# A two-layer hybrid decoder step on one core: page numbers read per head, states loaded over three tiles, the end of the last head reordered

## The diff under test

The 32 page numbers, all read into registers of SyncE ahead of the first head, are read two per tile in tiles 2 to 5 of each head, eight per head. The states of a head, issued in one block of 8 loads between heads (and ahead of the page numbers for head 0), are issued at tiles 1, 2 and 3 of their own head, three, three and two of them, each block behind that tile's weight load. In the last head, ScalarE makes 11 of the y_hi slices ahead of the Silu of tile 9 instead of 14, and the weight split that came right after that Silu comes behind all 16 slices; VectorE makes 7 of the y_lo slices ahead of the last gating product instead of 14. The update of the last head's states (16 operations of VectorE) is spread over the first four tiles of O0, for which the squares of that stage get another buffer; their store moves one pair of tiles back. The Silu table is asked for ahead of tile 8's wait in every head. At the end of O0, the split for tile A0 comes ahead of the last square and of the last two slices. The norm product of layer 1, placed at slice 12 of tile G1, comes behind that tile.

```diff
--- before.py
+++ after.py
@@ -249,7 +249,7 @@
         S1["vst"] = RS[:, 0:2 * DH].rearrange("p (a d) -> p a d", a=2)
         S1["gd"] = S1["pt"].rearrange("p a b -> p (a b)")[0:48, 0:160]
         cosT, sinT = S1["c1"][:, C1_COS:C1_COS + TA], S1["c1"][:, C1_SIN:C1_SIN + TA]
-        SQ = S0["ptdt"][:, 0:2 * TA].rearrange("p (a b) -> p a b", a=2)
+        SQS = S0["vT"], S0["ptdt"][:, 0:2 * TA].rearrange("p (a b) -> p a b", a=2)
         YROW = FINAL[:, 0:8192].rearrange("p (s c) -> p s c", s=4)
         YSROW = FINAL[:, 8192:8192 + D]
 
@@ -464,7 +464,7 @@
                 nc.vector.tensor_tensor(HL[:, k], XY[:, k], HH[:, k].bitcast(F32), ALU.subtract
                                         ).then_inc(S["h_ready"], 1); own.done("h_ready")
 
-        def out_dve(dve, own, r, base):
+        def out_dve(dve, own, r, base, late=None):
 
             def empty(i, j):
                 t = Tile(base, j, i, 2)
@@ -475,13 +475,15 @@
 
             def add_squares(i, j):
                 dve.wait_ge(S["sq_made"], i * 2 + (16 * r + j + 1))
-                nc.vector.tensor_tensor(RS[:], RS[:], SQ[:, j], ALU.add).then_inc(S["sq_sum"], 1)
+                nc.vector.tensor_tensor(RS[:], RS[:], SQS[r][:, j], ALU.add).then_inc(S["sq_sum"], 1)
                 own.done("sq_sum")
             own.step(nc.vector.memset(RS[:], 0.0))
-            with own.turns(7, {"sq_sum": 2}) as i:
+            for i in range(7):
                 for j in range(2):
                     empty(i, j)
                     add_squares(i, j)
+                    if late is not None and i < 2:
+                        late(range(4 * i + 2 * j, 4 * i + 2 * j + 2))
             empty(7, 0)
             add_squares(7, 0)
             for k in range(12 if r == 0 else 0):
@@ -498,7 +500,7 @@
                 t = Tile(base, j, i, 2)
                 act.wait_ge(proj_read[t.p], t.m + 1)
                 act.wait_ge(S["sq_sum"], i * 2 + (16 * r + j + 1))
-                nc.scalar.activation(SQ[:, j], XY[:, 2 * i + j, :], ACT.Square).then_inc(S["sq_made"], 1)
+                nc.scalar.activation(SQS[r][:, j], XY[:, 2 * i + j, :], ACT.Square).then_inc(S["sq_made"], 1)
                 own.done("sq_made")
             with own.turns(7, {"w_hi": 2, "sq_made": 2}) as i:
                 for j in range(2):
@@ -510,11 +512,11 @@
                 for k in range(14):
                     act.wait_ge(S["k_read"], KT - 1 + k + 1)
                     xg_hi(act, own, k)
+                split_hi(act, own, Tile(base, 1, 7, 2).ahead(2))
             square(7, 1)
             if r == 0:
                 for k in range(14, KT):
                     xg_hi(act, own, k)
-                split_hi(act, own, Tile(base, 1, 7, 2).ahead(2))
 
         def out_pe(pe, r, base, h_need):
             with pe.Fori(0, 7) as i:
@@ -535,7 +537,7 @@
                                  ).then_inc(S[f"x_res{j}"], 16)
             for i in range(8):
                 body(i, i == 7)
-                if i == 2 and late is not None:
+                if i == 3 and late is not None:
                     late()
 
         def ring(u):
@@ -625,8 +627,8 @@
                 sp.dma_start(S0["gbc"][:, h], g_scr[h:h + 1, :].partition_broadcast(P)
                              ).then_inc(S["g_bc"], 16)
 
-            def load_states(h):
-                for b in range(NS):
+            def load_states(h, rows):
+                for b in rows:
                     sp.dma_start(S0["cb"][:, b].rearrange("p (c e) -> p c e", c=2),
                                  I["state_mlstm_c"][b, bass.ds(h, 1)].rearrange("o (c p) e -> p (o c) e", p=P)
                                  ).then_inc(S["c_in"], 16)
@@ -640,12 +642,22 @@
             def head(h, last):
                 for j in range(10):
                     load_ahead(sp, M_BASE, j, h, 10, at_head, last)
+                    if 1 <= j < 4:
+                        if h and j == 1:
+                            sp.wait_ge(S["c_out"], h * (16 * NS))
+                        load_states(h, ((), range(0, 3), range(3, 6), range(6, NS))[j])
                     if j < 8:
 
                         lo, n = j % 4 * P, P - (j % 4 == 3)
                         b = bass.ds(2 * h + j // 4, 1)
                         sp.dma_start(O["kvw_s"][b, lo:lo + n], I["cache_kv_win"][b, lo + 1:lo + 1 + n]
                                      ).then_inc(S["win_out"], 16)
+                    if 2 <= j < 6:
+                        if h == 0 and j == 2:
+                            sp.wait_ge(S["small_in"], 16 * 10)
+                        for x in range(8 * h + 2 * j - 4, 8 * h + 2 * j - 2):
+                            page_of.append(sp.value_load(PAGES[0:1, x:x + 1], min_val=0,
+                                                         max_val=I["cache_kv_sel"].shape[0] - 1))
                     if j == 7:
 
                         sp.wait_ge(S["m_vd"], h + 1)
@@ -668,12 +680,7 @@
                              ).then_inc(S["n_out"], 16)
                 if not last:
                     store_states(h)
-                    sp.wait_ge(S["c_out"], (h + 1) * (16 * NS))
-                    load_states(h + 1)
-            load_states(0)
-            sp.wait_ge(S["small_in"], 16 * 10)
-            page_of = [sp.value_load(PAGES[0:1, x:x + 1], min_val=0, max_val=I["cache_kv_sel"].shape[0] - 1)
-                       for x in range(NS * NPG)]
+            page_of = []
             for h in range(4):
                 head(h, h == 3)
 
@@ -944,9 +951,8 @@
 
 
             out_pe(pe, 0, O0_BASE, KT)
-            project(pe, Tile(G1_BASE, 0), 2 * KT, part=(0, 12))
+            project(pe, Tile(G1_BASE, 0), 2 * KT)
             norm_pe(pe, 1)
-            project(pe, Tile(G1_BASE, 0), 2 * KT, part=(12, KT))
             c1 = S1["c1"]
 
             def gates():
@@ -1301,6 +1307,7 @@
                     act.wait_ge(S["m_oy"], 2 * h + j + 1)
                     A(S0["qT"][:, j], XY[:, 8 + 2 * h + j, :], ACT.Square).then_inc(S["m_sq"], 1); own.done("m_sq")
                 t = Tile(M_BASE, 8, h, 10)
+                table(own, ACT.Silu)
                 act.wait_ge(S["proj_done"], t.n + 1)
                 A(halves(S0["kT"][:, 0]), ps2(t), ACT.Silu).then_inc(proj_read[t.p], 1); act.wait_ge(proj_read[t.p], t.m + 1)
                 split_hi(act, own, t.ahead(2))
@@ -1308,17 +1315,20 @@
                 act.wait_ge(S["m_var"], h + 1)
                 A(RS[:], RS[:], ACT.Sqrt).then_inc(S["m_sqrt"], 1); own.done("m_sqrt")
                 t = Tile(M_BASE, 9, h, 10)
-                table(own, ACT.Silu)
                 if h == 3:
                     act.wait_ge(S["m_yz"], 8)
                     act.wait_ge(S["pl_y"], 9)
-                    y_hi(act, own, 0, range(KT - 2))
+                    y_hi(act, own, 0, range(11))
+                table(own, ACT.Silu)
                 act.wait_ge(S["proj_done"], t.n + 1)
                 A(halves(S0["kT"][:, 1]), ps2(t), ACT.Silu).then_inc(proj_read[t.p], 1); act.wait_ge(proj_read[t.p], t.m + 1)
-                split_hi(act, own, t.ahead(2))
-
-            act.wait_ge(S["m_yz"], 10)
-            y_hi(act, own, 0, range(KT - 2, KT), O0_BASE)
+                if h < 3:
+                    split_hi(act, own, t.ahead(2))
+            y_hi(act, own, 0, range(11, KT - 2), O0_BASE)
+            for j in range(2):
+                act.wait_ge(S["m_yz"], 9 + j)
+                y_hi(act, own, 0, (KT - 2 + j,), O0_BASE)
+            split_hi(act, own, Tile(M_BASE, 9, 3, 10).ahead(2))
             out_act(act, own, 0, O0_BASE)
             act.wait_ge(proj_read[0], (G1_BASE + 1) // 2)
             act.wait_ge(proj_read[1], G1_BASE // 2)
@@ -1639,10 +1649,10 @@
                 dve.wait_ge(S["m_sq"], 2 * h + 2)
                 TT(qT[:, 0], qT[:, 0], qT[:, 1], ALU.add).then_inc(S["m_sqs"], 1); own.done("m_sqs")
 
-                def new_states():
+                def new_states(rows=range(NS)):
                     dve.wait_ge(S["c_sc"], 8 * h + 8)
                     dve.wait_ge(S["v_in"], h * 16 + 16)
-                    for b in range(NS):
+                    for b in rows:
                         for c in range(2):
                             STT(cb[:, b, c * HD:(c + 1) * HD], S0["vb"][:, b], KDW[:, c, b:b + 1],
                                 cb[:, b, c * HD:(c + 1) * HD], ALU.mult, ALU.add).then_inc(S["m_cn"], 1); own.done("m_cn")
@@ -1658,19 +1668,18 @@
                               ALU.mult, ALU.mult)
                 step(ins)
                 if h == 3:
-                    y_lo(dve, own, 0, range(KT - 2))
+                    y_lo(dve, own, 0, range(7))
                 t9 = Tile(M_BASE, 9, h, 10)
                 dve.wait_ge(proj_read[t9.p], t9.m + 1)
                 for j in range(2):
                     y = XY[:, bass.ds(8 + 2 * h + j, 1), :]
                     TT(y, y, kT[:, j:j + 1], ALU.mult).then_inc(S["m_yz"], 1); own.done("m_yz")
                 if h == 3:
-                    y_lo(dve, own, 0, range(KT - 2, KT))
```

(4 more changed lines are left out.)

## The program it belongs to

```python
h = rmsnorm(x, norm_g)                                  # layer 0
proj = jnp.einsum('btd,de->bte', h, w_in)               # u, z_p, q, k, v, o, z_m, gates
...
hcell = hcell * jax.nn.sigmoid(o.astype(f32)).reshape(shp)
hcell = hcell * lax.rsqrt(jnp.mean(hcell * hcell, axis=-1, keepdims=True) + EPS)
y_m = (hcell.reshape(B, T, M_W) * mh_norm_g.astype(f32)).astype(x.dtype) * jax.nn.silu(z_m)
y = jnp.einsum('bte,ed->btd', jnp.concatenate([y_pool, y_m], axis=-1), w_out)
return x + y.astype(x.dtype), new_pool, c1, n1, m1
...
c_new = dec[..., None, None] * c + jnp.einsum('bsh,bshd,bshe->bhde', ws, k, v)   # state of each sample and head
...
h = rmsnorm(x, norm_g)                                  # layer 1
proj = jnp.einsum('btd,de->bte', h, w_in)
...
rows = cache_kv_sel[page_table[...]]                    # pages of the past, gathered by number
```

## The kernel as it stood

| | before |
|---|---|
| median of 3 runs | 2286.8 us (2285.0 to 2291.83) |
| profiled execution | 2283.63 us, span 2281.9 us |
| TensorE busy, share of span | 2152.8 us, 94% |
| VectorE, ScalarE, GpSimd busy | 38%, 31%, 33% |
| mean granted TensorE clock | 0.981 |
| matmuls of TensorE in 25 us, all busy, at clock 1.00 (325 to 350 us) | 210 |
| chain that ended last: L366 matmuls, "issue", L344 GpSimd | 33%, 32%, 15% |

### Its profile

One profiled execution on the slowest core, in us unless ns is written; L12 is line 12 of the kernel. 1 busy time (PEld: TensorE's weight loads), 2 busy tenths in 40 slices (PEclk: granted clock), 3 DMA queues, 4 the chain that ended last, 5 costly groups with the idle time before them and its releaser, 6 DMA issues.

```text
span 2281.9 us, 43898 instructions
## 1 busy us (share of the span) xinstructions
PE 2152.8 (94%) x17957; PEld 2042.5 (90%) x17957; DVE 874.5 (38%) x1820; ACT 718.6 (31%) x998; POOL 757.6 (33%) x588
## 2 busy tenths in 40 slices
PE   3899969999999989999999999999999999999995
PEld 3899969999999989999988998899889998889995
DVE  6412203315033342115346632664346533663114
ACT  4322113324233342224224422342224322353221
POOL 1244422442434333444431243114331333113440
PEclk7999989999999999999999999999999999999998
DMA  6223354645637423546544345343634344324431
GB/s 224 82 79 80 107 159 130 171 139 125 203 94 208 130 81 98 149 114 209 144 107 130 85 126 139 85 134 94 164 100 116 94 131 119 109 78 117 115 101 77
DMA packets 453109, 282.11 MB, mean 124 GB/s; under 512 B 17112, under 2 KB 445720, under 8 KB 450611
## 3 DMA queue, kind: packets, MB, share of 16 engines
q1 hardware_dynamic: 452939, 279.71, 43.6%
HBM read 250.86 MB, written 45.99 MB: 130 GB/s over the span
## 4 chain that ended last, share of the span: by engine, by line
PE 45%; issue 32%; POOL 15%; DVE 6%; ACT 1%; POOLq 0%; DVEq 0%; ACTq 0%
PE ps L366 33%; POOL w_lo L344 15%; PE ps L1087 3%; PE ps L1182 2%; PE ps L1159 2%; PE ps L1186 1%; PE ps L986 1%; PE ps L1121 1%; PE ps L1011 1%; DVE scratch L1799 1%; PE ps L1190 1%; DVE scratch L1788 1%; DVE xy L1944 1%; DVE scratch L1790 0%; PE ps L997 0%
## 5 line engine op out<-in xcount | busy, mean ns | idle before, releaser
L344 POOL TENSOR_TENSOR w_lo<-w_raw,w_hi 128x512 fp32r<-128x512 f32 x584 | 757.4, 1328 | 1473.1 <-ACT w_hi L328 1144.3
L366 PE MATMUL ps<-h_hi,w_hi 128*128 128x260 f32 x4672 | 973.4, 290 | 50.4 <-POOL w_lo L344 25.1
L366 PE MATMUL ps<-h_hi,w_lo 128*128 128x260 f32 x4672 | 943.7, 284 | 0.0
L366 PE MATMUL ps<-h_lo,w_hi 128*128 128x260 f32 x4672 | 942.2, 283 | 0.0
L366 PEld LDWEIGHTS ps<-h_hi,w_hi 128*128 128x128 f32 x4672 | 727.4, 190 | 76.9 <-issue 34.5
L366 PEld LDWEIGHTS ps<-h_hi,w_lo 128*128 128x128 f32 x4672 | 722.6, 189 | 0.0
L366 PEld LDWEIGHTS ps<-h_lo,w_hi 128*128 128x128 f32 x4672 | 721.9, 189 | 0.0
L328 ACT ACTIVATE w_hi<-w_raw 128x2048 fp32r<-128x2048 f32 x134 | 256.7, 1916 | 120.2 <-PE ps L366 79.8
L473 DVE TENSOR_TENSOR xy<-ps,x_res 128x520 f32 (+1 forms) x32 | 22.4, 700 | 269.1 <-PE ps L366 268.7
L1386 ACT ACTIVATE scratch<-ps,scratch 128x128 f32<-128x128 f32 (+3 forms) x128 | 66.3, 523 | 133.5 <-DVE scratch L1827 133.0
L501 ACT ACTIVATE scratch<-xy 128x520 f32 (+1 forms) x32 | 20.4, 639 | 278.9 <-DVE xy L473 278.9
(11 more groups left out here) (326 smaller groups left out, 1800.6 us busy)
## 6 DMA issues: line engine op xcount, KB each, us to landing
w_raw<-in_w_in SPq DMA_DIRECT2D x114, 1024.0 KB, 5.7
w_raw<-in_w_out SPq DMA_DIRECT2D x32, 1024.0 KB, 6.1
scratch<-in_cache_kv_sel SPq DMA_DIRECT2D x256, 64.0 KB, 1.9
scratch<-in_cache_kv_win SPq DMA_DIRECT2D x128, 128.0 KB, 2.5
scratch<-in_cache_kv_cmp SPq DMA_DIRECT2D x256, 64.0 KB, 2.0
out_kvw_s<-in_cache_kv_win SPq DMA_DIRECT2D x24, 512.0 KB, 6.6
x_scratch<-xy SPq DMA_DIRECT2D x2, 4160.0 KB, 14.7
x_res<-x_scratch SPq DMA_DIRECT2D x32, 260.0 KB, 6.3
```

The costliest lines, as they stand in the source:

```text
L344: ins = nc.gpsimd.tensor_tensor(WL[:, t.p, k:k + 4], WR[:, t.p, k:k + 4], WH[:, t.p, k:k + 4].bitcast(F32), ALU.subtract)
L366: mm = nc.tensor.matmul(PS[:, bank + c, 0:HALF], lhsT=w[:, t.p, k, :], rhs=h[:, k, c * HALF:(c + 1) * HALF], start=(k == 0 and x == 0), st ...
```

## Expected

TensorE was taken to bound the kernel, with only its few gaps and the slower clock around them to win. Sum: 2286.8 - 20 - 9 = about 2258 us; predicted 2259 us, range 2252 to 2269.

## Timing with the edit

The edit saved 1.3% of the run time.

The changed kernel takes 2258.15 us (median of 4 runs, 2254.48 to 2259.91) against 2287.3 us (4 runs, 2285.0 to 2291.83): a ratio of 0.9868, with a 95% interval of 0.9849 to 0.9888, so 29.2 us less. The profiled executions are 23.8 us apart (spans 2281.9 and 2258.1 us), 5.4 us less than the medians: the profiled one of the changed kernel was the slowest of its four (2259.91 us), that of the kernel before was faster than its four (2283.63 us).

What follows compares the result with a forecast made beforehand.

Steps and rivals of the forecast that it cites:

- Head 0: Start of head 0: weight load out near 281 us closes the 18.0 us wait; with the lower clock 18 + 2 = 20 us.
- two page reads and three state loads fit into a tile: Heads' tiles: about 4 us of SyncE per tile should fit into a tile of 11.4 us.
- The way to slower: Three tiles of each head: weight loads delayed 3 us beyond slack, 36 us in all, about 2294 us; chance of slower 0.03.
- The end of head 3: End of head 3: spread update and earlier slices shorten TensorE's waits, and the lower clock there goes; taken as 9 us.
- the wait for the split: End of head 3: the spread update removes TensorE's second wait, about 4 us, for a split.
- The wait for slices: End of head 3: earlier slices should remove about half of TensorE's first wait, 5.9 us.
- The clock term: End of head 3: the lower clock costs another 2.6 us; 120 matmuls would need 14.2 us, not 16.84.
- G1: Tile G1: early split removes a 2.9 us wait, but the late norm product may delay the next tile; 0, at worst 2 us lost.
- the Silu table's place and the later heads are off the path: Table and later heads: off TensorE's path; no gain entered in the sum.

## Review

### Why the prediction was right, and where its terms were off

The forecast was 2259 us; 2258.15 us was measured. The main cause of the gain is that SyncE no longer reads 32 page numbers and issues eight state loads ahead of the weight load of head 0: with only these two put back ahead of it, the stretch with head 0 took 20.3 us more, of a gain of 20.5 us there. The second cause, 10.1 us, is at the end of head 3: with the state update of VectorE put back into one block, the stretch there took 7.8 us more.

- Head 0, forecast 20 us (a wait of 18.0 us and 2 us of lower clock), measured 20.5 us (18.0 us of idle time and 2.5 us of busy time): the mechanism and the size were right. With only the page reads put back the stretch took 11.2 us more, with only head 0's states 5.4 us more: the reads are the larger part, 0.57 us of SyncE for each. The Trainium skill, page "DMA: Bandwidth & Descriptors", section "Latency and other measured facts", gives a floor of some 600 ns for a `tensor_load`, which is taken here to be the instruction behind such a read. The trace agrees about the size: 32 reads took 18.3 us, 0.57 us each, a little under that floor.
- That two page reads and three state loads fit into a tile without delaying its weights: right. TensorE's waits for splits fell from 25.1 us to 1.2 us in the whole kernel, and that one comes in the second attention tile, not in a head. The way to slower that the forecast named, weight loads late by 3 us in each of twelve tiles, did not occur.
- The end of head 3, forecast 9 us (its terms add up to 9.6), measured 10.1 us. Of these terms, the wait for the split (4.2 us) went altogether. The wait for slices fell from 5.9 to 3.8 us, so by 2.1 us and not by the 3 us taken. The clock term was mis-sized: 2.6 us were taken, from the window of 850 to 875 us alone, while TensorE's busy time in the stretch fell by 3.8 us (50.75 to 47.00 us). The next window of the kernel before, 875 to 900 us, had 201 matmuls at clock 0.95 against the usual 210, which is 1.1 us more.
- Within that stretch the forecast gave the new order of slices 3 us, half of the wait for them, and did not say which part of the clock term was its. With the old order and the spread update the stretch took 3.4 us more, of which 2.3 us are a lower clock behind one wait of 3.92 us; the new order cuts it into waits of at most 1.7 us, and the clock does not fall. With the update in one block and the new order it took 7.8 us more.
- G1 (the gate tile of layer 1), forecast 0 and at worst 2 us lost: the stretch took 64.06 us against 63.98, and 64.35 to 65.34 us in four of the five other executions with the same code there, so 0.1 to 1.4 us were lost. The wait of 2.9 us for the split of A0 (the first attention tile) went, as forecast, and what came instead was a wait of 2.5 us for a slice and one of 1.2 us for the split of A1, the next tile. The forecast named only the second. As the rows read, the first comes from VectorE, which makes the last slices of G1 while GpSimd splits A0: the last two pairs of slices took 2.65 and 2.44 us instead of 1.55 each. With the norm product back at slice 12 and the early split kept, the stretch took 63.05 us, 1.0 to 2.3 us less, so the late product did take back what the early split gave. No run puts the early split back alone.
- That the Silu table's place and the later heads are off the path: right, as far as the runs show. The run with the page reads and head 0's states put back ahead of head 0 keeps the spread states of heads 1 to 3 and the table, and its stretch to the end of head 3 took 550.13 us against 550.41 us before; equal code differs by up to 1.6 us there.

That the sum came out within 1 us of the median owes something to chance: the two gains make 30.6 us, more than the 29 us forecast, and the executions of one kernel spread over some 5 us. At the end of head 3 the terms missed in both directions, the slices by 0.9 us too much and the clock by 1.2 us too little.

### What to carry to other kernels

An engine that issues transfers in order pays for everything ahead of the next load: a read of a number into a register took 0.57 us here, as long as the issue of a weight load (0.37 to 0.64 us), and 32 in a row emptied a pipeline with 2 us of slack. Put such reads, and transfers that nobody needs yet, behind the weight loads, a few per tile. Where TensorE must wait, look at the granted clock behind the wait and not at the wait alone: here two waits of 1.7 us were cheaper than one of 3.92 us. That is no rule, as behind a wait of 2.46 us the clock fell in some executions and not in others (below). And when a wait vanishes, look for the next one in line before counting it as won.

### What the runs showed of the hardware

VectorE and GpSimd slow each other when both subtract or multiply slices in SBUF. Timeline of the changed kernel, VectorE and then GpSimd:

```profile
817.80 5.10 DVE L464 TENSOR_TENSOR h_lo<-xy,h_hi 128x520 fp32r<-128x520 f32 x7
822.94 1.43 DVE L1676 TENSOR_TENSOR xy<-xy,scratch 128x520 f32<-128x520 f32 x2
824.40 10.40 DVE L464 TENSOR_TENSOR h_lo<-xy,h_hi 128x520 fp32r<-128x520 f32 x9
...
810.69 5.05 POOL L344 TENSOR_TENSOR w_lo<-w_raw,w_hi 128x512 fp32r<-128x512 f32 x4 [6.26 <-ACT w_hi L328]
827.72 6.53 POOL L344 TENSOR_TENSOR w_lo<-w_raw,w_hi 128x512 fp32r<-128x512 f32 x4 [11.99 <-ACT w_hi L328]
```

Seven slices took 0.73 us each while GpSimd was idle, nine took 1.16 us each when it split in the midst of them, and that split took 6.53 us instead of 5.05. With the old order of slices the two gating products fell under a split and took 3.34 us instead of 1.43. The Trainium skill, page "SBUF — State Buffer", section "Who interferes with whom", says that a VectorE instruction with two SBUF inputs contends with a GpSimd instruction that reads SBUF; these rows agree. That the last slices of the changed kernel came late for this reason is read from the rows; no run took the contention away.

The granted clock: behind the wait of 3.92 us it was 0.56 over the next 6 us, as a mean of the levels of 1.2 and 2.4 GHz, and behind waits of 1.66 and 1.67 us a few us apart it stayed at 1.00, in each of six executions. But the same wait need not have the same price. Behind the wait of 2.46 us in G1, in code that is the same, the windows of the next 4 us are these, first in the changed kernel and then with the page reads alone put back:

```profile
1022.89:1026.89 4.00, 4.00 (x33) 3.88 (x32) 0.82 (x2) 0.84 (x2) 0.00 (x0) 1.00 0.79 275
...
1031.83:1035.83 4.00, 4.00 (x21) 3.62 (x20) 0.59 (x1) 0.00 (x0) 0.00 (x0) 0.62 0.79 275
```

The clock was 1.00 in two of the five executions with this wait and 0.59 to 0.64 in three, where TensorE's busy time in the stretch with G1 was some 1.6 us longer (61.8 against 60.2 us). Even behind a wait of 1.81 us, with the norm product at slice 12, it was 0.73 from 1020 to 1024 us. It differs between executions elsewhere too: 0.86 against 1.00 from 75 to 100 us, 3.4 us of time. So a single pair of profiles does not place a difference of a few us; here the runs with equal code do.
